# The last five 4 MB weight units in chunks of 1 MB over all partitions, and a sliding bound on what is under way

## The diff under test

The wide transfers of the last five units of `w_down` take a quarter of the columns over all partitions (one chunk of 128 rows of the matrix, 8 KB in each partition) in place of every fourth partition with 32 KB. TensorE waits for the first two of them before the first half of the unit, and for the other two before the second half. The list of amounts under way gives way to a formula: 2.5 MB plus an eighth of what is still to come, at most 8 MB. It begins to bind when 44 MB are left, which is the start of `w_down`; for the last five transfers it gives 2.88, 2.75, 2.63, 2.56 and 2.5 MB. A transfer goes out when it and those under way fit into the amount. The order of the bytes and all arithmetic stay.

```diff
--- before.py
+++ after.py
@@ -59,8 +59,8 @@
 FLIGHT = 3
 QUARTERS = 4
 MB = 256 * 1024
-UNDER_WAY = 8 * MB
-TAIL_UNDER_WAY = [2 * MB, 5 * MB // 2, 3 * MB, 4 * MB, 5 * MB]
+CHUNK_UNITS = 5
+MOST, LEAST, SLOPE = 8 * MB, 5 * MB // 2, 8
 GLU_K = STEP // (2 * DC)
 GLU_UNITS = KC // GLU_K
 C_K = STEP // (GROUPS * P)
@@ -273,22 +273,28 @@
                 laps, signals = (second_lap, second_loaded) if q % 2 else (lap, part_loaded)
                 laps[slot] += 1
                 parts.append((signals[slot], 16 * laps[slot]))
-                transfers.append((n, slice(q, P, QUARTERS) if wide else slice(0, P), *parts[-1]))
+                by_chunks = AT_DOWN + DOWN_FULL - CHUNK_UNITS <= n < AT_DOWN + DOWN_FULL
+                rows, cols = slice(0, P), slice(0, size)
+                if by_chunks:
+                    cols = slice(q * size // QUARTERS, (q + 1) * size // QUARTERS)
+                elif wide:
+                    rows = slice(q, P, QUARTERS)
+                transfers.append((n, rows, cols, *parts[-1]))
             taken = 2 if wide else 1
             unit_slots.append((turn, taken, parts))
             turn += taken
 
         def words(t):
 
-            n, rows, _, _ = transfers[t]
-            return len(range(P)[rows]) * stream[n][1]
+            _, rows, cols, _, _ = transfers[t]
+            return len(range(P)[rows]) * (cols.stop - cols.start)
 
         def must_have_landed(t):
 
             if transfers[t][0] < AT_OUT:
                 return t - FLIGHT
-            left = len(transfers) - 1 - t
-            under_way = TAIL_UNDER_WAY[left] if left < len(TAIL_UNDER_WAY) else UNDER_WAY
+            left = sum(words(i) for i in range(t + 1, len(transfers)))
+            under_way = min(MOST, LEAST + left // SLOPE)
             return min(m for m in range(t) if sum(words(i) for i in range(m + 1, t + 1)) <= under_way)
 
         def must_be_free(n):
@@ -330,15 +336,15 @@
             for h in range(WH):
                 sp.dma_start(x_rows[:, h, :], x_win[h * P:(h + 1) * P, :]).then_inc(x_loaded[h], 16)
             sp.dma_start(dt_cols[:, :, :], w_dt).then_inc(dtw_loaded, 16)
-            for t, (n, rows, signal, landed) in enumerate(transfers):
-                src, size = stream[n]
+            for t, (n, rows, cols, signal, landed) in enumerate(transfers):
+                src, _ = stream[n]
                 at = unit_slots[n][0] % SLOTS * STEP
                 if t >= FLIGHT:
-                    _, _, earlier, earlier_landed = transfers[must_have_landed(t)]
+                    _, _, _, earlier, earlier_landed = transfers[must_have_landed(t)]
                     sp.wait_ge(earlier, earlier_landed)
                 if must_be_free(n) >= 0:
                     sp.wait_ge(multiplied, must_be_free(n) + 1)
-                sp.dma_start(ring[rows, at:at + size], src[rows, :]).then_inc(signal, 16)
+                sp.dma_start(ring[rows, at + cols.start:at + cols.stop], src[rows, cols]).then_inc(signal, 16)
             sp.wait_ge(out_made, 1)
             sp.dma_start(out, h_row[:, :]).then_inc(stored, 16)
             sp.wait_ge(stored, 16)
@@ -771,9 +777,13 @@
             def unit(n, q=0):
 
                 turn, _, parts = unit_slots[n]
-                if q == 0:
-                    for signal, landed in parts:
-                        pe.wait_ge(signal, landed)
+                half = QUARTERS // 2
+                if AT_DOWN + DOWN_FULL - CHUNK_UNITS <= n < AT_DOWN + DOWN_FULL:
+                    needed = parts[half * q:half * (q + 1)]
+                else:
+                    needed = [] if q else parts
+                for signal, landed in needed:
+                    pe.wait_ge(signal, landed)
                 at, size = turn % SLOTS * STEP, stream[n][1]
                 if size <= STEP:
                     return ring[:, at:at + size]
```

## The program it belongs to

```python
D_MODEL, SEQ, D_FF = 2048, 256, 5632
def reference(x, ...):
    h = rmsnorm(x, norm_mix_pre[l])
    proj = h @ w_in[l]
    ...                     # gated depthwise convolution -> u, SSD scan -> y
    mix = jnp.concatenate([u, y], axis=-1) @ w_out[l]
    x = x + rmsnorm(mix, norm_mix_post[l])
    h = rmsnorm(x, norm_ffn_pre[l])
    f = (jax.nn.silu(h @ w_gate[l]) * (h @ w_up[l])) @ w_down[l]
    return x + rmsnorm(f, norm_ffn_post[l])
```

## The kernel as it stood

| what | value |
|---|---|
| median time, 3 runs | 601.29 us (599.32 to 601.86) |
| span of the profiled execution, slowest core (core 7) | 598.7 us |
| spans of all cores | 595.4 to 598.7 us |
| TensorE matmul busy | 365.4 us (61%) |
| bytes moved by DMA | 200.25 MB, mean 334 GB/s |
| DMA share of the chain that ended last | 98% |

### One profiled run, no edit

One profiled execution on the slowest core, in us unless ns is written; L12 is line 12 of the kernel. 1 busy time (PEld: TensorE's weight loads), 2 busy tenths in 40 slices (PEclk: granted clock), 3 DMA queues, 4 the chain that ended last, 5 costly groups with the idle time before them and its releaser, 6 DMA issues.

```text
span 598.7 us, 5935 instructions; the slowest of 8 cores (595.4 to 598.7 us)
## 1 busy us (share of the span) xinstructions
PE 365.4 (61%) x2577; PEld 182.9 (31%) x2577; DVE 65.4 (11%) x124; ACT 53.6 (9%) x108; POOL 6.0 (1%) x26
## 2 busy tenths in 40 slices
PE   3999999999955444643355434556546433554346
PEld 3758558587521111110111001111111212232123
DVE  2241011477300100000000000000000000000001
ACT  3242011221410100000000000000000100000000
POOL 3000000000000000000000000000000000000000
PEclk9999999999986767677767876776676687667767
DMA  8999999999999999999999999999999999999975
GB/s 268 332 342 342 339 340 338 346 349 342 343 345 342 345 342 342 350 343 339 348 332 352 342 340 342 339 343 348 345 339 351 347 338 344 345 337 341 347 272 160
DMA packets 11649, 200.25 MB, mean 334 GB/s; under 512 B 2916, under 2 KB 3172, under 8 KB 3560
## 3 DMA queue, kind: packets, MB, share of 16 engines
q1 hardware_dynamic: 11472, 199.63, 97.6%
q10 hardware_dynamic: 152, 0.24, 0.1%
HBM read 199.60 MB, written 0.26 MB: 334 GB/s over the span
## 4 chain that ended last, share of the span: by engine, by line
DMA 98%; SPq 0%; issue 0%; PE 0%; DVE 0%; ACT 0%; DVEq 0%
DMA ring<-in_w_ffn 44%; DMA ring<-in_w_down 20%; DMA ring<-in_w_glu 13%; DMA ring<-in_w_out 8%; DMA ring<-in_w_z 3%; DMA ring<-in_w_c 3%; DMA ring<-in_w_blocks 3%; DMA ring<-in_w_last 2%; DMA ring<-in_w_end 1%; SPq L341 0%; SPq L331 0%; DVE h_row L767 0%; PE ps L959 0%; ACT sq_work L507 0%; SPq L332 0%
## 5 line engine op out<-in xcount | busy, mean ns | idle before, releaser
L1028 PE MATMUL ps<-ring,h_t 128*32 128x512 f32 (+1 forms) x768 | 129.6, 842 | 133.0 <-DMA ring<-in_w_ffn 133.0
L1028 PEld LDWEIGHTS ps<-ring,h_t 128*32 128x32 f32 x768 | 35.0, 156 | 225.1 <-issue 225.1
L959 PE MATMUL ps<-ring,hid_t 128*32 128x256 f32 x704 | 62.0, 525 | 67.8 <-DMA ring<-in_w_down 66.9
L849 PE MATMUL ps<-x_t,ring 128*128 128x256 f32 x384 | 84.6, 380 | 0.0
L849 PEld LDWEIGHTS ps<-x_t,ring 128*128 128x128 f32 x384 | 72.6, 190 | 12.6 <-issue 2.9
L959 PEld LDWEIGHTS ps<-ring,hid_t 128*32 128x32 f32 x704 | 31.5, 149 | 98.1 <-issue 91.4
L756 DVE TENSOR_TENSOR hidden<-ps,silu_gate 128x512 f32<-128x512 f32 (+1 forms) x3 | 1.9, 647 | 262.0 <-PE ps L1028 262.0
L827 PE MATMUL ps<-ring,x_t 128*64 128x512 f32 x128 | 28.3, 595 | 0.0
L535 ACT ACTIVATE silu_gate<-ps 128x512 f32<-128x512 f32 (+1 forms) x3 | 1.7, 562 | 238.0 <-PE ps L1028 238.0
L959 PE MATMUL ps<-ring,y_t 128*32 128x512 f32 x64 | 12.2, 929 | 11.7 <-DMA ring<-in_w_out 11.7
L639 DVE SCALAR_TENSOR_TENSOR xs_t<-x_pad,par,xs_t 128x256 f32<-128x256 f32 x24 | 11.6, 484 | 45.8 <-ACT x_pad L438 45.2
(11 more groups left out here) (157 smaller groups left out, 139.5 us busy)
## 6 DMA issues: line engine op xcount, KB each, us to landing
ring<-in_w_ffn SPq DMA_DIRECT2D x64, 1024.0 KB, 24.5
ring<-in_w_down SPq DMA_DIRECT2D x40, 1024.0 KB, 24.5
ring<-in_w_ffn SPq DMA_DIRECT2D x32, 768.0 KB, 22.9
ring<-in_w_glu SPq DMA_DIRECT2D x8, 2048.0 KB, 19.3
ring<-in_w_out SPq DMA_DIRECT2D x16, 1024.0 KB, 24.1
ring<-in_w_blocks SPq DMA_DIRECT2D x6, 2048.0 KB, 18.7
ring<-in_w_z SPq DMA_DIRECT2D x4, 2048.0 KB, 19.0
ring<-in_w_c SPq DMA_DIRECT2D x2, 2048.0 KB, 18.3
```

The costliest lines, as they stand in the source:

```text
L849: last = pe.matmul(ps[:, block_bank(m), 0:WIN], w[:, b, k, :], x_t[:, k, :], start=(k == 0), stop=(k == KC - 1))
L959: last = pe.matmul(tile(bank, j)[:, 0:width], chunk, w[:, i, j, b, :], start=(first and i == 0), stop=(final and i == len(chunks) - 1))
L1028: last = pe.matmul(tile(pass_banks(i)[g], j)[:, 0:width], h_t[:, k, :], w[:, g, j, :], start=(k == 0), stop=(k == KC - 1))
```

## Measured

Change in run time: +0.39%.

The changed kernel takes 602.76 us against 599.9 us for the one before on the same chip (medians of 6 runs each). The ratio is 1.0039, 95% interval 1.0026 to 1.0052: slower by 0.4%, about 2.3 us by the ratio. One of the six runs of the changed kernel (621.26 us) fell into a slower state of the chip and does not count in the ratio. The measured time lies inside the range that was given. In the profiled executions the spans of the cores went from 595.4–598.7 us to 597.5–600.9 us.

The account below looks back on a forecast made before the run. The weight stream was taken as the bound. Of some 5 us lost at the end, set against 3 us of new gaps, 1 to 2 us would be won from 601.29: 600.0 us, range 596.5 to 603.5.

Parts of the forecast that it names:

- The gain from a bound that slides over all of `w_down`: Over w_down, shrinking the amount under way earlier draws engines and cores together; 1 to 2 us won of some 5.
- about 5 us that thin stretches cost at the end: From 570 us on, rates below 345 GB/s cost 0.3 + 0.6 + 2.7 us up to 585 us, 1.2 to 1.5 behind.
- The cost of too little under way for the last pieces: In the last 8 to 12 MB, 2 to 3 MB under way instead of 3 to 5 brings gaps back, 3 us.
- The sign it was looked for by: In the last 8 to 12 MB, the DMA engines' busy share would be about 0.9 over 30 us.
- The stronger form: Last 24 MB: few 1 MB transfers starve faster engines, 7 us lost, about 606 us; slower by over 0.5% given 0.15.
- TensorE is not the limit: In the weight stream, a 4 MB unit costs TensorE 5.2 to 5.9 us and arrives every 12.3 us.
- waiting for halves takes nothing off the path: At the last units, half waits gain nothing themselves; they keep the last 112 matmuls, 9.5 us, from becoming the limit.
- The 5.3 us behind the last landing: After in_w_end lands at 593.3 us, 5.3 us of sums, scale and store that the change leaves alone.

## Looking back

### Why the prediction was wrong, point by point

**The main cause.** The kernel is bound by its weight stream, and the last weights arrive later. The part of the change that does most of it is the amount that the last five transfers (three of 1 MB, two of 0.5 MB) may have under way: 2.5 to 2.9 MB in place of 5, 4, 3, 2.5 and 2 MB. With the old amounts put back for these five alone, the changed kernel goes from 1.0039 to 1.0016 of the time before, a difference of 0.23%, give or take 0.17 by the two intervals. In the old layout (each transfer over every fourth partition), the new amounts everywhere measured 1.0048 and the new amounts for `w_down` alone 1.0009, a difference of 0.39%, give or take 0.15. The remaining 1.0016 is not split further: the layout in chunks and the waits by halves, with the old amounts, show 1.0015 (1.0006 to 1.0024) alone, and the sliding bound over `w_down` 1.0009 (1.0000 to 1.0019) alone.

**How it comes about.** The sliding bound moves a loss, it does not remove it. The kernel before loses rate in the last 20 us (319 and 281 GB/s, mean of the cores, against about 345). The changed kernel loses it earlier, 312 and 315 GB/s from 550 to 570 us where it was 336 and 348, and a core is 0.84 million bytes behind by then, 2.4 us. The amounts bring this, for with the chunks and the old amounts the cores move 344 and 346 GB/s there (on a chip that is 0.6% faster). With the old amounts for the last five transfers in the changed kernel, most of the backlog is made up at the end: the cores move 342 and 309 GB/s in the last 20 us, end 0.1 million bytes (0.3 us) behind, and TensorE takes up the last half chunk of weights only 0.4 us later than before. With the new amounts they move 325 and 297 GB/s, 0.62 million bytes (1.8 us) remain, and the last half chunk is taken up 2.3 us later (594.0 against 591.7 us, mean of the cores).

With about two transfers of 1 MB under way (2.1 million bytes), one lands 6.8 to 7.7 us after its issue. That works out at 272 to 308 GB/s, and the windows of the same core show 294 and 295. The 8 MB of before took 24.5 us to land, 8.4 million bytes in 24.5 us or 342 GB/s. The Trainium skill (DMA: Bandwidth & Descriptors, section "Anatomy of one DMA — SWDGE (gpsimd) path") gives a DMA a fixed cost of some 2 us beside the time of its bytes, for transfers that GpSimd issues. The traces agree in direction, for transfers that the sync engine issues: by an estimate 2.1 million bytes take 6.1 us at 345 GB/s, and the transfers took 6.8 to 7.7. That such a fixed part is what lowers the rate was not tried by itself.

**The gain from a bound that slides over all of `w_down`.** The prediction said that shrinking the amount early draws engines and cores together, and so wins back some of about 5 us that thin stretches cost at the end. It expected 1 to 2 us won on balance beside a cost of 3 us, so it counted on a gain of 4 to 5 us from this. This is the step that failed. Nothing was won: the new amounts over `w_down` alone, with the old ones for the last five transfers, measured 1.0009 (1.0000 to 1.0019), which is 0 to 1.1 us lost. In that run the cores' spans lie 2.9 us apart in the mean in place of 3.4, a difference within the noise, and their mean span is 0.8 us longer. In the changed kernel they lie 4.1 us apart in the mean of five runs. Nor were there 5 us to win: that sum was read on the slowest core (156 GB/s in one window), and in the mean of the eight cores the rates of 319 and 281 GB/s are 2.6 us short of 345. How far the engines within a core were drawn together was not looked at.

**The cost of too little under way for the last pieces.** The prediction put this at 3 us, a share of about 0.9 over 30 us, and took it to be outweighed. The cost is real and was of about the right size. What the last five amounts cost is the difference of two runs, 0.23% in the new layout (1.4 us) and 0.39% in the old one (2.3 us). The sign it was looked for by was wrong. The busy share stayed at 0.96 in the mean over 580 to 590 us while the rate was 297 GB/s; the loss shows in GB/s, not in the share. The stronger form, thin over the last 24 MB and 606 us in all, did not come: from 520 to 550 us the cores of the changed kernel still moved 338 to 343 GB/s.

**"TensorE is not the limit", and waiting for halves takes nothing off the path.** The traces bear this out: ahead of the last whole chunk TensorE stands idle for 3.3 us in the changed kernel. Leaving out 20 of the last 32 matmul instructions adds a little: the changed kernel still had 1.0030 of the time before (the same edit in the kernel before: 1.0008). The waits by halves were not timed apart from the chunks.

**The 5.3 us behind the last landing, which were to be left alone.** They became 5.8 us in the mean of the cores. Before, TensorE works without a gap from 582.4 to 591.9 us on the slowest core, and the granted clock is 1.00, its 2.4 GHz level, from 589 us on. In the changed kernel it stands idle for 3.3 us ahead of the last chunk, and from 592.5 to 595.5 us the granted clock is 0.50, the 1.2 GHz level. The window view, us, busy of engines, granted clock, DMA share, GB/s, before (core 7) and changed (core 2):

```profile
593.50:594.00 0.50, 0.50 (x16) 0.28 (x12) 0.25 (x1) 0.00 (x0) 0.00 (x0) 1.00 0.00 0
```

```profile
591.50:592.00 0.50, 0.00 (x0) 0.00 (x0) 0.00 (x0) 0.00 (x0) 0.00 (x0) 1.00 0.91 303
...
592.50:593.00 0.50, 0.50 (x8) 0.27 (x12) 0.00 (x0) 0.00 (x0) 0.00 (x0) 0.50 0.83 279
...
595.00:595.50 0.50, 0.50 (x12) 0.23 (x8) 0.00 (x0) 0.18 (x1) 0.00 (x0) 0.50 0.00 0
```

The last eight matmuls take 0.64 us at the high level and 1.08 us at the low one, which is most of the 0.5 us.

**The chunks over all partitions** were given no price. Together with the waits by halves they have one of 0.15% (0.9 us) with the old amounts. In the four kernels with chunks whose windows were compared (the old amounts, the new, one amount put back, and the last five put back) the mean rate dips to 326 to 335 GB/s from 510 to 520 us, and not in the kernels without chunks (342 to 347), about when the first transfers in chunks join those by rows. That is 0.3 to 0.5 us; where the rest lies is open, and whether layout and new amounts add up cannot be told from these intervals.

### What to carry to other kernels

In a stream that is bound by bandwidth, a bound on what is under way can be loose until late (8 MB here until the last 4 MB of the stream), and what the last few transfers may have under way is worth measuring number by number: half a megabyte less for one of them cost 0.3% here. Shrinking the amount early did not buy a better end here; it moved the thin stretch forward, and the end must then be wide enough to catch up. Judge the last stretch by the bytes that the cores are behind and by when the last piece is taken up, not by the busy share of the engines, and read what there is to win on all cores and not on the slowest alone.

### What the runs showed of the hardware that was not expected

- The DMA engines' busy share can stay near 1 while they move 10 to 15% less. The eight cores of the changed kernel show 0.99 at 315 GB/s from 560 to 570 us, where the kernel before shows 1.01 at 348; on one core it was 1.01 at 294 GB/s.
- The last three steps of TensorE, each behind a wait for weights (the last whole chunk and the two halves of the one after it), start 1.18 to 1.28 us apart on the slowest core of both kernels, at either clock and with 2 or 8 matmul instructions in a step. On core 1 of the kernel before no more than 8 GB/s were moved from 590.0 us until the output was stored, and the last step still started at 590.7. What sets this spacing was not tried.
- Two matmul instructions of 128x256 for one 32-column tile take as long as eight for four tiles (1.06 against 1.08 us at the low clock, with ends that the profile models), so leaving out tiles side by side frees next to no time.
